# Feed-forward of a two-block layer on eight cores: activations stationary, weights moving, twelve landing places of 1 MB pairs

**Profiler page.** The page is one execution under the profiler, slowest core; times in us unless marked ns, Lnnn a source line. Parts: engine busy times, 40 slices in busy tenths (PEclk is TensorE's granted clock), DMA queues, the critical chain, the costliest instruction groups (busy, mean ns, idle before and its releaser), DMA issues.

```text
span 1564.0 us, 25936 instructions; the slowest of 8 cores (1551.9 to 1564.0 us)
## 1 busy us (share of the span) xinstructions
PE 1374.3 (88%) x10712; PEld 1117.6 (71%) x10712; DVE 875.5 (56%) x1369; ACT 689.8 (44%) x1124; POOL 706.5 (45%) x397
## 2 busy tenths in 40 slices
PE   4899999988888899999999999999986787378777
PEld 4887878877777799999999999999952322122222
DVE  5542677777445777666666665767735413333333
ACT  5434656656433377555555555555621221200000
POOL 1547744421666457655555555677720100332220
PEclk9999999989999999999999999999998897599999
DMA  7676644432000479877777777788999999499997
GB/s 222 209 208 192 178 131 137 141 116 81 16 17 17 141 231 294 266 251 255 256 252 252 261 245 255 216 239 254 257 285 331 335 329 312 136 335 331 337 335 252
DMA packets 91590, 348.38 MB, mean 223 GB/s; under 512 B 10272, under 2 KB 14512, under 8 KB 83152
## 3 DMA queue, kind: packets, MB, share of 16 engines
q1 hardware_dynamic: 76368, 272.24, 54.9%
q0 software_dynamic: 11936, 72.11, 14.5%
q10 hardware_dynamic: 3168, 2.36, 0.6%
HBM read 345.62 MB, written 1.05 MB: 222 GB/s over the span
## 4 chain that ended last, share of the span: by engine, by line
PE 58%; DMA 22%; DVE 12%; POOL 3%; ACT 3%; issue 2%; SPq 0%; ACTq 0%; DVEq 0%; POOLq 0%
PE ps L817 28%; PE ps L819 12%; DMA arena<-v,raw 10%; PE ps L804 4%; PE ps L1068 3%; DMA arena<-w_in 3%; DMA raw<-w_out 2%; PE ps L872 2%; DVE wl L1757 2%; POOL wl L692 2%; DMA under_w<-w_wq 1%; DMA arena<-w_wq 1%; PE ps L1344 1%; DMA xT<-x 1%; DMA under_w<-w_in 1%
## 5 line engine op out<-in xcount | busy, mean ns | idle before, releaser
L817 PE MATMUL ps<-uhl,wh 128*128 128x320 f32 (+2 forms) x1488 | 411.4, 358 | 28.4 <-DVE uhl L1736 19.4
L692 POOL TENSOR_TENSOR wl<-raw,wh 128x1024 fp32r<-128x1024 f32 x123 | 301.3, 2455 | 292.7 <-ACT wh L1374 291.8
L819 PE MATMUL ps<-uhl,wl 128*128 128x160 f32 (+2 forms) x1488 | 361.7, 243 | 0.0
L817 PEld LDWEIGHTS ps<-uhl,wh 128*128 128x128 f32 x1488 | 283.2, 190 | 37.9 <-issue 20.9
L1374 ACT ACTIVATE wh<-raw 128x1024 fp32r<-128x1024 f32 x226 | 230.3, 1040 | 170.0 <-PE ps L819 81.1
L819 PEld LDWEIGHTS ps<-uhl,wl 128*128 128x128 f32 x1488 | 288.0, 194 | 0.3 <-issue 0.2
L1757 DVE TENSOR_TENSOR wl<-raw,wh 128x1024 fp32r<-128x1024 f32 (+1 forms) x103 | 179.1, 1743 | 40.3 <-ACT wh L1374 40.3
L2305 DVE SCALAR_TENSOR_TENSOR arena<-arena,ps 128x2048 f32<-128x2048 f32 x32 | 73.2, 2288 | 134.2 <-DMA arena<-v,raw 134.2
L692 POOL TENSOR_TENSOR wl<-arena,wh 128x1024 fp32r<-128x1024 f32 x45 | 114.6, 2551 | 73.5 <-ACT wh L1374 73.5
L817 PE MATMUL ps<-uhl,more_w 128*128 128x320 f32 x464 | 123.2, 349 | 0.1
L817 PE MATMUL ps<-ghl,wh 128*128 128x320 f32 x448 | 121.0, 355 | 2.4 <-DVE wl L1757 2.4
(11 more groups left out here) (401 smaller groups left out, 2627.4 us busy)
## 6 DMA issues: line engine op xcount, KB each, us to landing
raw<-w_gu SPq DMA_DIRECT2D x88, 512.0 KB, 4.8
arena<-w_gu SPq DMA_DIRECT2D x88, 512.0 KB, 4.7
raw<-w_z SPq DMA_DIRECT2D x54, 512.0 KB, 4.5
raw<-w_qkv SPq DMA_DIRECT2D x48, 512.0 KB, 4.7
raw<-w_out SPq DMA_DIRECT2D x40, 512.0 KB, 5.0
raw<-w_down SPq DMA_DIRECT2D x40, 512.0 KB, 5.7
arena<-w_down SPq DMA_DIRECT2D x40, 512.0 KB, 5.9
under_w<-w_in SPq DMA_DIRECT2D x10, 1024.0 KB, 22.7
```

The costliest lines, as they stand in the source:

```text
L692: pool.tensor_tensor(w_lo(g)[:, 0:width], raw_of(g)[:, 0:width], w_hi(g)[:, 0:width].bitcast(F32), ALU.subtract).then_inc(lo_by["pool"], 1)
L817: pe.matmul(bank(b)[:, at:at + 2 * n].rearrange("p (n t) -> p n t", n=2), w_hi(g)[:, tile_c], pair[:, :, k0 + c, cols], start=first and c ...
L819: ins = pe.matmul(bank(b)[:, at:at + n], w_lo(g)[:, tile_c], pair[:, 0, k0 + c, cols], start=False, stop=last and c == kt - 1, skip_group_ ...
```

**Starting point.**

| | before |
|---|---|
| time, median of 3 | 1564.37 us (1561.4 to 1570.44) |
| profiled execution | 1565.79 us, span of its slowest core 1564.0 us |
| cores | 1551.9 to 1564.0 us, granted clock 0.955 to 0.964 |
| TensorE products, busy | 1374.3 us, 88% |
| TensorE weight loads, busy | 1117.6 us, 71% |
| VectorE / ScalarE / GpSimd busy | 875.5 / 689.8 / 706.5 us |
| read from HBM | 345.62 MB, 222 GB/s over the span |

**Computes.**

```python
h = h + mixed @ w_out[l]
u = rms_norm(h, norm2_g[l])
gate, up = jnp.split(u @ w_gate_up[l], 2, axis=-1)     # 2048 -> 2 x 5632
h = h + (jax.nn.silu(gate) * up) @ w_down[l]           # 5632 -> 2048
```

**Modification.** For gate and up, and for down, the activations become the stationary operand (128 tokens wide) and 512 columns of weights move past them, so that the sums come out with tokens on partitions. A pair of units is now one 1 MB transfer, cut from the same arrays in HBM: 4 feature tiles deep and 512 columns wide, in pieces of 2 KB. The 128 early tokens take three rounded products per feature tile (high by high, low by high, high by low). The 32 last tokens take plain float32 products with the weights as they landed; four column groups of the array each take 128 of the 512 columns. The plain products of a pair are issued ahead of its rounded ones (except for the very first pairs). Silu and the product of gate and up are taken on rows of 512 columns, with the normalization as a factor per token, and the result is turned back by five transposes per block (11 blocks of gate and up, 4 of down). There are 12 landing places until the second block (the four new ones in the half of the activations' buffer that lies unused) and 24 from then on. Down has 88 full units and no half ones; the bytes are the same.

```diff
-STAGES = [... ("gu", 176), ("down", 96), ...]
+PAIRS, PAIR_U, BLOCK_U = 11, 16, 22
+STAGES = [... ("gu", 176), ("down", 88), ...]
-RAW2, W2 = 8, 6
+RAW2, W2 = 12, 6
-LAST_RING = 20
+LAST_RING = RAW2 + 2 * W2
...
+u_raw, more_raw = view(under_, DT * T, 4, SLOT), view(arena, MORE_RAW, 4, SLOT)
+UN = view(uhl_, 0, 2, DT, P)
...
+def row_source(name, j):
+    if name == "w_gu":
+        n, half, s = j // PAIR_U, j // UKT % 2, j % UKT
+        first, apart = 2 * UKT * n + 2 * half, 4
+    else:
+        first, apart, s = 4 * DOWN_U * (j // BLOCK_U), DOWN_U, j % BLOCK_U
+    first += s // 4
+    k = 4 * (s // 2 % 2)
+    return A[name][first:first + 3 * apart + 1:apart, :, k * P:(k + 4) * P].rearrange("i p c -> p i c")
+def wait_pair_free(g):
...
+    elif g >= G0 + RAW2:
+        for n in range(2):
+            wait_split(sp, g + n - RAW2)
+        sp.wait_ge(plain_used, g + 2 - RAW2 - G0)
...
-            for n in range(FT):
-                for j in range(2):
-                    for k in range(2):
-                        pair_unit(2 * (n % 2) + j, G0 + 4 * n + 2 * j + k, UHL, UKT * k, first=k == 0, last=k == 1,
-                                  cols=LATE).then_inc(w_used, 1)
...
+def plain_rows(r, g, plain, first, last):
+    for k in range(4):
+        for q in range(4):
+            at = q % 2 * 4 * P + k * P
+            ins = pe.matmul(bank(r)[q * OWN:(q + 1) * OWN, 0:P], plain(k),
+                            raw_of(g + q // 2)[:, at:at + P], start=first and k == 0, stop=last and k == 3)
+    ins.then_inc(plain_used, 2)
+def rounded_rows(a, g, hi, lo, first, last, each=None):
+    for n in range(2):
+        wait_split(pe, g + n)
+    for k in range(4):
...
+        cols = slice(k * P, (k + 1) * P)
+        for m, (x, w) in enumerate(((hi, hi_pair), (lo, hi_pair), (hi, lo_pair))):
+            ins = pe.matmul(tiled(bank(a), P), x(k), tiled(w(g))[:, :, cols], start=first and k == m == 0,
+                            stop=last and k == 3 and m == 2)
+    ins.then_inc(w_used, 2)
+def turn_rows_back(done):
+    for c in range(4):
+        pe.transpose(bank(4)[:, c * P:(c + 1) * P], EARLY_ROWS[:, c * P:(c + 1) * P], ident)
+    pe.transpose(bank(5)[:, 0:P], LAST_ROWS, ident).then_inc(done, 1)
...
+for n in range(PAIRS):
+    if n:
+        pe.wait_ge(gu_kept, 2 * n)
+    for half in range(2):
+        if n and half:
+            pe.wait_ge(product_made, 2 * n)
+        for s in range(4):
+            k0 = 4 * s
+            g = G0 + PAIR_U * n + UKT * half + 2 * s
...
+            arrived(g)
+            plain_rows(2 * half + 1, g, lambda k: U_LAST[:, k0 + k, :], s == 0, s == 3)
+            rounded_rows(2 * half, g, lambda k: UN[:, 0, k0 + k, :], lambda k: UN[:, 1, k0 + k, :],
+                         s == 0, s == 3, ...)
...
+            if n and s == 2 and half == 0:
+                turn_product(n - 1)
...
+for b in range(4):
...
+    for s in range(PAIRS):
...
+        plain_rows(2 * (b % 2) + 1, D0 + BLOCK_U * b + 2 * s, lambda k: G_LAST[:, k0 + k, :], s == 0,
+                   s == PAIRS - 1)
+        rounded_rows(2 * (b % 2), D0 + BLOCK_U * b + 2 * s, lambda k: gh[:, k0 + k, :],
+                     lambda k: gl[:, k0 + k, :], s == 0, s == PAIRS - 1)
+        if s == 2 and b == 0:
+            turn_product(PAIRS - 1)
+        elif s == 2:
+            turn_down(b - 1)
...
+def make_product(n):                                      # VectorE
+    dve.wait_ge(w_used, G0 + PAIR_U * (n + 1))
+    dve.wait_ge(gu_kept, 2 * n + 2)
...
+    dve.scalar_tensor_tensor(out=EARLY_ROWS, in0=bank(2), scalar=TOKEN_RSTD[:, 0:1], in1=GS,
+                             op0=ALU.mult, op1=ALU.mult).then_inc(product_made, 1)
+    dve.scalar_tensor_tensor(out=LAST_ROWS, in0=bank(3)[:, 0:P], scalar=TOKEN_RSTD[:, 1:2], in1=GS_LAST,
+                             op0=ALU.mult, op1=ALU.mult).then_inc(product_made, 1)
```

More of the change, by code:

```diff
@@ L67 @@
 DOWN_U = 6
-STAGES = [("qkv", 48), ("z", 54), ("out", 32), ("gu", 176), ("down", 96), ("in2", 52), ("out2", 32), ("wq", 32)]
+PAIRS, PAIR_U, BLOCK_U = 11, 16, 22
+STAGES = [("qkv", 48), ("z", 54), ("out", 32), ("gu", 176), ("down", 88), ("in2", 52), ("out2", 32), ("wq", 32)]
 BASE = {}
@@ L111, in raw_slot, with before_w, in_halves @@
     return slot_of(g, RAW2)
-LAST_RING = 20
+LAST_RING = RAW2 + 2 * W2
 def last_pos(g):
     return (g - B2) % LAST_RING
-def last_in_slot(g, late):
+def before_w(g):
     if g < RING:
-        return None
+        return 0
     if g < G0 + RING:
[L128 to L138, removed]
+        return g - RING + 1
+    return g - W2 + 1 if g >= G0 + W2 else G0
+def in_halves(g):
     return g >= B2 and last_pos(g) >= RAW2
 def arrival(g):
-    if in_pairs(g):
-        return RAW2 + (last_pos(g) - RAW2) // 2
-    return raw_slot(B2 + last_pos(g) if g >= B2 else g)
+    if g < G0:
+        return g % RING
+    n = (last_pos(g) if g >= B2 else (g - G0) % RAW2) // 2
+    return (2, 0, 1, 3)[n] if n < 4 else n
 FILL = []
 for _g in range(UNITS):
-    FILL.append(1 + sum(arrival(_k) == arrival(_g) for _k in range(_g)) // (2 if in_pairs(_g) else 1))
+    _same = [_k for _k in range(_g + 1) if arrival(_k) == arrival(_g)]
+    FILL.append(sum(_k < G0 for _k in _same) + sum(_k >= G0 and _k % 2 == 0 for _k in _same))
+assert G0 % 2 == 0 and (B2 - G0) % RAW2 == 0
 def low_maker(g):
@@ L297 @@
 LOW_RANK_AFTER = BASE["z"] - 5
-SQUARES_AFTER = 3
+SQUARES_AFTER = UKT - 1
+DOWN_KEPT, DOWN_TURNED = 8, 4
 ROTATED_AT, SCORED_AT, TURNED_FROM, WEIGHED_FROM = 4, 6, 9, 12
@@ L401, in pair_of @@
         def pair_of(g):
[L403 to L404 removed]
+            if in_halves(g):
+                s = slot_of(B2 - W2 + (last_pos(g) - RAW2) // 2, W2)
+                return spare_w[:, :, s, :] if s < RING else spare_more[:, :, s - RING, :]
+            s = raw_slot(B2 + last_pos(g) if g >= B2 else g)
+            return raw[:, s:s + 2, :] if s < RING else u_raw[:, s - 4:s - 2, :] if s < 8 else more_raw[:, s - 8:s - 6, :]
         def raw_of(g):
[L407 to L410, removed]
+            return raw[:, g % RING, :] if g < G0 else pair_of(g - g % 2)[:, g % 2, :]
         def w_hi(g):
@@ L418, in w_lo, with pair_at, hi_pair, lo_pair @@
             return wl[:, s, :] if s < RING else more_w[:, 1, s - RING, :]
-        GHL = view(ghl_, 0, 2, FT, N1)
+        def pair_at(g, first, more):
+            s = slot_of(g, W2)
+            places = first[:, s:s + 2, :] if s < RING else more[:, s - RING:s - RING + 2, :]
+            return places.rearrange("p n c -> p (n c)")
+        def hi_pair(g):
+            return pair_at(g, wh, more_w[:, 0])
+        def lo_pair(g):
+            return pair_at(g, wl, more_w[:, 1])
+        GHL = view(ghl_, 0, 2, FT, P)
         gh, gl = GHL[:, 0], GHL[:, 1]
+        G_LAST, U_LAST = view(arena, 2 * FT * P, FT, OWN), view(arena, 2 * FT * P + FT * OWN, DT, OWN)
         ident, ones, blk = cst("ident"), cst("ones"), cst("blk")
@@ L586, in build @@
         rows_in = [sem(f"rows_in{s}") for s in range(NROWS)]
-        w_in = [sem(f"w_in{s}") for s in range(RAW2)]
+        w_in = [sem(f"w_in{s}") for s in range(8)]
         hi_ready = sem("w_hi")
@@ L603, in build @@
             "keys_masked"))
-        hi_done, sq_in, sums_scaled = (sem(n) for n in ("u_hi", "squares_added", "sums_scaled"))
+        hi_done, sq_in, token_rstd = (sem(n) for n in ("u_hi", "squares_added", "token_rstd"))
         bk_tr, st_read, res_attn = sem("keys_turned"), sem("state_read"), sem("attention_added")
@@ new lines, in wait_pair_free @@
+            def wait_pair_free(g):
+                if g >= B2 + LAST_RING:
+                    sp.wait_ge(w_used, g + 2 - LAST_RING)
+                elif in_halves(g):
+                    sp.wait_ge(w_used, B2 - W2 + (last_pos(g) - RAW2) // 2 + 1)
+                elif g >= G0 + RAW2:
+                    for n in range(2):
+                        wait_split(sp, g + n - RAW2)
+                    sp.wait_ge(plain_used, g + 2 - RAW2 - G0)
+                elif g >= G0 + 8:
+                    sp.wait_ge(w_used, G0)
+                elif g >= G0 + RING:
+                    sp.wait_ge(w_used, BASE["out"] + DT)
+                else:
+                    for n in range(2):
+                        wait_split(sp, g + n - RING)
@@ L658, in fetch @@
[L658 to L662, removed]
-                    else:
-                        wait_split(sp, before)
-                sp.dma_start(raw_of(g)[:, 0:width], A[name][j, :, 0:width]).then_inc(arrival_sem(g), 16)
+                if g < G0:
+                    if g >= RING:
+                        wait_split(sp, g - RING)
+                    sp.dma_start(raw_of(g), A[name][j]).then_inc(arrival_sem(g), 16)
+                elif g % 2 == 0:
+                    wait_pair_free(g)
+                    if g < B2:
+                        place, source = pair_of(g).rearrange("p n (i c) -> p (n i) c", i=2), row_source(name, j)
+                    else:
```

(200 more changed lines are left out.)

112 lines of the change are left out of this document (33 added, 79 removed).

**Forecast.** TensorE was taken to bound the feed-forward: 132 pairs at 3.75 us are 495 us, plus about 12 us for turns, 507 against 549, a gain of 42 us. Forecast 1522 us, range 1478 to 1565.

**Effect.** Run time went down by 1.4%.

| | before | after |
|---|---|---|
| time, median | 1564.76 us (1561.4 to 1570.44) | 1544.5 us (1541.74 to 1612.03) |
| ratio | | 0.9859, 95% interval 0.9826 to 0.9891: 22 us faster |
| span of the profiled slowest core | 1564.0 us | 1539.8 us |

The forecast was 1522 us, a gain of 42 us.

A forecast was written before the change was run, and what follows sets the result against it.

The forecast's parts named there:

- TensorE bounds the feed-forward: Feed-forward before the change: TensorE busy throughout 330 us at clock 1.00, DMA at 0.79; 4.16 us for two units.
- Twelve rounded products in 2.5 us: Gate, up and down, 128 early tokens: twelve products of 512 columns per two units, at 0.21 us each, take 2.5 us.
- 32 plain records in 1.1 to 1.4 us: Gate, up and down, 32 last tokens: 16 plain products, two records each, in four column groups, take 1.1 to 1.4 us.
- The loads of the narrow products might not overlap, and the kernel be slower: Plain products: 110 ns load per record gives near 1820 us, 58 ns about 1600 us; chance of slower 0.15.
- Fifteen turns of the result back through TensorE in 12 us: Feed-forward: fifteen turns of the result back through TensorE add about 12 us to the 495 us of pairs.
- DMA the next limit at 300 GB/s, 3.5 us for 1 MB, just under TensorE: Feed-forward weight transfers: 2 KB pieces should reach about 300 GB/s, 3.5 us for 1 MB, making DMA the next limit.
- 5 us from four more landing places, taken back by the turn behind the last block of down: DMA-bound stage after down: 2 MB more arrives early, perhaps 5 us gained, which the last down block's later turn takes back.

**Why the prediction was half right.**

**What made the kernel faster.** TensorE's products bound the feed-forward before and after, and with the activations stationary they need less time: the median pair (two units of weights, 1 MB) takes 3.98 us instead of 4.16 us, 24 us over 132 pairs. Before, a pair was 32 products of 320 and 160 columns, 7680 columns in all; now it is twelve of 512, 6144 columns, besides the plain products. The transposes that turn the result back take some 8 us of this gain. Around this pace the kernel before lost another 9.5 us, most of it in the first pair and at the border of gate and up with down, where TensorE waited and then ran in part at a granted clock of 0.50; the changed kernel lost about 2 us. So the products of gate, up and down take 535.1 us instead of 558.5. That it is TensorE's work and not delivery, two runs show: with eight landing places instead of twelve a pair still took 3.98 us at a granted clock of 1.00, and with three quarters of the plain products left out the median pair fell to 3.35 us, by about the time of the products left out. Another 6.9 us come from the DMA-bound stage behind, through the twelve landing places; 7.5 us are lost ahead, of which the larger transfers explain 3 to 5; and 4.6 us are gained after the first gather of expert rows, where the cause was not tried.

**TensorE bounds the feed-forward: right.** It was busy for all of a 328 us stretch of gate and up after the change, too.

**Twelve rounded products in 2.5 us: the step that failed.** The prediction took the like products of the attention's values, 189 in 47.0 us, and subtracted 7.4 us of idle, for 0.21 us each. The view that listed this idle sums the idle of the products and that of their weight loads, which wait for the same thing. The view of waits of the kernel before has the two apart:

```profile
PEld ps L872 <- POOL wl L692: 4.5, 4, 2.1
...
PE ps L872 <- POOL wl L692: 2.9, 3, 1.7
```

(47.0 - 2.9) / 189 is 0.233 us, and the start of each next product is indeed 0.23 us on, where a row below stands for two or one:

```profile
112.07 0.62 PE L872 MATMUL ps<-wh,uhl 128*128 128x512 f32 x2
112.53 0.40 PE L872 MATMUL ps<-wl,uhl 128*128 128x512 f32 x1
112.76 0.62 PE L872 MATMUL ps<-wh,uhl 128*128 128x512 f32 x2
```

Three in 0.69 us make 2.76 us for twelve, 0.26 us a pair or 34 us over 132 pairs more than the 2.5 us forecast. That alone is larger than the 28 us by which the feed-forward, at 535.1 us, missed the forecast 507 us. In the changed kernel the rounded part of a pair took 2.96 us, with its share of the changes. The forecast was low on the other side too: it put the feed-forward before at 549 us, 132 pairs at 4.16 us, and it took 558.5 us, with the 9.5 us of waiting and low clock. So the feed-forward gained 23.4 us, not 42.

**32 plain records in 1.1 to 1.4 us: right in sum, for another reason.** The forecast meant the 16 plain products of a pair, two records each. The four column groups do run together: the 32 records took 1.01 us, less than forecast. The Trainium skill's page "TensorEngine Tiling (Array Packing)", When to Use Tiling, has a stationary side of 32 columns as the case for four column groups; this trace agrees, as 32 records of 273 ns each fit in 1.08 us. What the prediction did not name is that changing between full-array and column-group products costs time. With the plain products of two pairs issued together, half of the changes went and a pair fell from 3.98 to 3.81 us; so the two changes of a pair cost 0.33 us, if all cost the same. The plain products by themselves and the changes make about 1.2 us (3.98 less 2.76). That this lies within 1.1 to 1.4 us is luck.

**The loads of the narrow products might not overlap, and the kernel be slower: not so.** 1.01 us for 32 records is 32 ns each, where this rival had 110 ns a record, or 58 ns. The forecast had about 1600 us for 58 ns and called that half of the loss; 1600 us does follow from 58 ns, but half of the loss that it had for 110 ns, with 1820 us, would be near 1690 us.

**Fifteen turns of the result back through TensorE in 12 us: too high.** A pair with a turn in it took 4.52 us, 0.54 more than the median pair, so fifteen take 8 us.

**DMA the next limit at 300 GB/s, 3.5 us for 1 MB, just under TensorE: the order right, the size low.** With three quarters of the plain products left out, gate and up stopped at 274 GB/s and a DMA share of 0.97, which is 3.83 us for 1 MB. A piece of 2 KB took 116 ns of a DMA engine by these numbers, where 300 GB/s from sixteen engines supposes 109.

**5 us from four more landing places, taken back by the turn behind the last block of down: the first half right.** From the last product of down to the first gather of expert rows the changed kernel took 194.3 us with eight places and 187.7 with twelve. Nothing was taken back: the kernel before, with eight places and no turn, took 194.6 us. Issuing the plain products last also lost 6.5 us there; the places then come free later.

**Not foreseen: 1 MB transfers delay the end of the stage ahead.** ScalarE works in order and waited up to 6.3 us for the first pair; the last tiles of the stage before stood behind that wait. With the first two pairs fetched as four transfers, that stage ended 10.6 us after the first fetch, instead of 15.7 us in the changed kernel and 13 to 15 us in other runs on the same chip. By the start of the seventh pair of the feed-forward the difference was down to 2.2 us (40.3 against 42.5 us), and the kernel before was no earlier there, at 42.2 us: it had waited in its first pair. So 3 to 5 us move ahead of the feed-forward, and only part of them is lost.

**What to carry to other kernels.**

Take the price of one product from the distance between starts in the timeline; idle that a view lists for a line can hold the same wait twice, once for products and once for weight loads. Where full-array and column-group products alternate, issue each kind in longer runs: halving the changes took the kernel from 0.986 to 0.975 of the time before the change. At the head of a stream, where an engine that works in order waits for the whole of a transfer, smaller ones let the stage ahead end sooner; measure further on what is left of it.

**What the runs showed of the hardware.**

In the traces before and after the change the granted clock had two values, 1.00 and 0.50 (2.4 and 1.2 GHz). On another chip it took a third. In the run with eight landing places there, one core had this in gate and up:

```profile
660.00:980.00 320.00, 320.00 (x3189) 244.72 (x3192) 196.66 (x99) 156.11 (x179) 169.77 (x72) 0.86 0.84 235
```

TensorE was busy throughout. In pieces of that stretch the granted clock was 1.00, in others 0.81; a pair took 3.98 us in the first and 4.56 us in the second. The Trainium skill's page "TensorE: Matmul & The Clock Gate", Seeing it yourself, tells of a limiter that takes a die to 13/16 of the clock, which is 0.8125: the traces agree with the level. That page of the Trainium skill would budget for it in all-core work; in the changed kernel's own trace the stretch from 612 to 940 us was granted 1.00. On the chip with the third value the kernel before the change took 1558.7 to 1565.1 us in seven executions, while the kernel with the plain products of two pairs together, 1527.5 us elsewhere, took 1589.7 to 1593.8 us in five, and those with eight places and with four transfers 1596.1 to 1656.5 us in twelve. So a gain measured on one chip need not hold on another. Why the clock falls there is open.

Transfers of the same 1 MB in 2 KB pieces landed in a median of 8.2 to 8.4 us in gate and up, where the four blocks of a pair lie 2 MB apart in HBM, and in 5.4 to 6.1 us in down, where they lie 3 MB apart; the DMA shares were 0.95 at 266 GB/s and 0.80 at 260 GB/s. Whether the distance is a cause is open: no run changed it. It is not the only one, as with the plain products of two pairs issued together the transfers of down took 7.3 to 7.8 us at the same distance.
